# Up projection of an encoder block with its weights stationary, 64 columns at a time

## The chip, the cores and the metric

The kernel runs on the 8 cores of one Trainium2 chip, four cores on each of two dies. Each core computes 64 of the 512 tokens and needs no result of another. The time is device microseconds of the slowest core; lower is better. The profile shows one execution, on its slowest core, core 2.

## The reference

One block of a streaming encoder, float32, `D_MODEL` 1024, 512 tokens, `D_FF` 4096: attention over a window and an RWKV-7 recurrence, merged, and then the feed-forward part that the change touches:

```python
    x = x + rms_norm((merged @ w_out).astype(x.dtype), post_mix_g)

    hf = rms_norm(x, pre_ffn_g)
    ff = jnp.square(jax.nn.relu(hf @ w_ff_up)) @ w_ff_down
    return x + rms_norm(ff.astype(x.dtype), post_ffn_g)
```

## The kernel before, in words

Activations of the own 64 tokens lie transposed in SBUF: `hf` is (128 channels, 8 blocks of channels, 64 tokens), `f` the same with 32 blocks. The large projections are cut into 25 *jobs* of up to 512 output columns. The jobs of the up projection are `UP_J` = 15 to 22, those of the down projection `DOWN_J` = 23 and 24. The weights of a job come in *panels*: from `BB_J` on a panel is 4 blocks of 128 rows by 512 columns, 1 MB. An up job has two panels, a down job eight.

SyncE issues the panel DMAs in order of their number (`panel`, L302). The 40 panels from `BB_J` on share 16 buffers; panel n of these goes out once the semaphore `panel_mm` says that panel n-16 has been used. So the sixteen `w_down` panels follow into the buffers that the sixteen `w_up` panels held: up panels 8 to 15 (in this count) are held by buffers `panel_179` to `panel_186` of the listings, 16 to 23 by `panel_171` to `panel_178`.

TensorE's program for a job (`panel_mm`, L509) has the activations stationary: block kc of `hf`, 128 rows by 64 tokens, is loaded into one half of the array's columns, and 512 weight columns stream past it. Even kc go to PSUM partitions 0 to 63, odd kc to 64 to 127. The bank of job j is 6 + j % 2. The result is two partial sums, tokens on the partitions, so ScalarE copies the bank to SBUF (`evict`, L882) and four more matmuls with the constant `fold` add the halves and turn the block back to channels on partitions (`combine`, L524) in bank 5. `run` writes the fold of job j behind the panels of job j+1. Two jobs, 1,024 columns, fill bank 5; ScalarE then takes relu of it into `rl` (L1154), and VectorE squares that into an eighth of `f` at a time, two up jobs to each (L1524). Every float32 matmul stands in the trace as two records, each with its weight load.

The order on an engine is the order in which its program is written; semaphores join the engines. `job_ev` counts evicted jobs and is what lets job j+2 use the bank of job j; `cmb_free` says that bank 5 has been read; `comb_mm` counts folds.

Lines that serve as comparison: L711 (attention's product with V) and L847 (the transposition of the recurrence's output) have 128 rows, 64 stationary and 64 streamed columns, and alternate between the column halves; L811 (the recurrence's product with its state) has the same size and stays on one half; L838 and L839 do two matmuls on one half and then two on the other.

Of the kernel before, what the change touches and what calls it, by code (L numbers as in the profile page):

```python
# [20 lines left out]
ACT = mybir.ActivationFunctionType  # L21
# [3 lines left out]
P = 128  # L25
T = 512
D = 1024
KC = D // P
CH = 64
# [32 lines left out]
Q_J, GD_J, R_J, GA_J, GB_J, BA_J, BB_J, OUT_J, UP_J, DOWN_J = 0, 2, 3, 5, 7, 9, 11, 13, 15, 23  # L62
# [3 lines left out]
PK, PKT = 2, 4  # L66
# [3 lines left out]
def build(nc, xT, w_in, cols, sinks, onehot, rel_bias, wdec, waaa, wgate, w_br, w_out, w_up, w_down, out):  # L70
    sems = {}

    def S(name):
        if name not in sems:
            sems[name] = nc.alloc_semaphore(name)
        return sems[name]

    def after(engine, name, value):

        if value > 0:  # L80
            engine.wait_ge(S(name), value)
# [3 lines left out]
    def at_kib(name, shape, kib, dt=F32):  # L85
# [84 lines left out]
    yc, ysq, yB, xown, mix, x1, hf = (at_kib(n, [KC, CH], 10 + 2 * i) for i, n in enumerate(  # L170
        ("yc", "ysq", "yB", "xown", "mix", "x1", "hf")))
    rl = [at_kib(f"rl{i}", [KC, CH], 24 + 2 * i) for i in range(2)]
# [14 lines left out]
    def bank(b, n=1):  # L187
        return PS[:, T * b:T * (b + n)]
# [18 lines left out]
    def v8(ap):  # L207
        return ap.rearrange("p (m t) -> p m t", m=KC)
# [32 lines left out]
    first_panel = [sum(jobs[i][3] // job_pk[i] for i in range(j)) for j in range(NJOB + 1)]  # L241
# [5 lines left out]
    def panel_slot(n):  # L247

        if n < TAIL:
            return ring[n % RING], S(f"panel_in{n % RING}"), n // RING  # L250
        k = (n - TAIL) % len(tail)
        return tail[k], S(f"tail_in{k}"), (n - TAIL) // len(tail)
# [214 lines left out]
    def _(pe):  # L467
        mm, tr = nc.tensor.matmul, nc.tensor.transpose
# [58 lines left out]
        def run(*js, behind=None, last=True):  # L527

            for j in js:
                for i, n in enumerate(range(first_panel[j], first_panel[j + 1])):  # L530
                    panel_mm(n)
                    if behind is not None and i == min(KC // job_pk[j], 4) - 1:
                        combine(behind)
                behind = j
            if last:
                combine(behind)
# [62 lines left out]
        for g in range(2):  # L599
            for kc in range(KC):  # L600
                r = mm(bank(0)[:, P * g:P * g + P], kvw[:, kc, P * g:P * g + P], hown[:, kc, :], start=(kc == 0),
                       stop=(kc == KC - 1))
        for kc in range(KC):
            r = mm(bank(0)[:, 2 * P:3 * P], hown[:, kc, :], kvw[:, kc, 2 * P:], start=(kc == 0), stop=(kc == KC - 1))
# [6 lines left out]
        for i, (hh, C) in enumerate(head_half):  # L611
# [13 lines left out]
            for oo in range(2):  # L625
                for mm_ in range(4):
                    for e in range(2):
                        o = (e + oo) % 2
                        m = 4 * hh + mm_
                        c0 = P * (4 * e + mm_)  # L630
                        r = mm(ps[64 * o:64 * o + 64, c0:c0 + P],  # L631
                               atl[64 * e:64 * e + 64, m, P * C + CH * o:P * C + CH * o + CH],
                               bk[64 * e:64 * e + 64, m, 2 * C + o, :], start=True, stop=True)
# [4 lines left out]
            for mm_ in range(4):  # L638
                r = tr(bank(4)[:, P * mm_:P * mm_ + P], atl[:, 4 * hh + mm_, P * C:P * C + P], ident[:])
# [44 lines left out]
        for mm_ in range(4):  # L684
            for hh in range(2):
                m = 4 * hh + mm_
                for e in range(2):
                    r = mm(bank(2 + hh)[64 * e:64 * e + 64, :].rearrange("p (a s) -> p a s", s=P)[:, mm_, :],
                           q[64 * e:64 * e + 64, m, :], kd[64 * e:64 * e + 64, hh, :], start=True, stop=True)
# [40 lines left out]
        for u, (pair, k, s) in enumerate(units):  # L730
# [14 lines left out]
            else:  # L745
# [4 lines left out]
                for hh in range(2):  # L750
# [3 lines left out]
                    for x in range(32):  # L754
                        h, n, i = 8 * hh + x // 4, x // 2 % 2, x % 2
                        o, half = (i + s) % 2, (n + i) % 2
                        rows, cols_ = slice(64 * o, 64 * o + 64), slice(64 * half, 64 * half + 64)
                        r = mm(bank(2 * i, 2)[cols_, CH * h:CH * h + CH], RA[2 * pair + i][rows, h, cols_],  # L758
                               XT[rows, 2 * pair + i, h, :], start=True, stop=True)
# [15 lines left out]
        for m in range(KC):  # L775
            ms_ = slice(P * m, P * m + P)
            mm(bank(7)[:, CH * m:CH * m + CH], wg[:, 0, ms_], sg[:, 0, :], start=True, stop=False)
            r = mm(bank(7)[:, CH * m:CH * m + CH], wg[0:GDN - P, 1, ms_], sg[0:GDN - P, 1, :], start=False, stop=True)
# [25 lines left out]
        for c in range(NCH):  # L804
            for hh in range(2):
# [3 lines left out]
                for i in range(8):  # L809
                    h = 8 * hh + i  # L810
                    r = mm(bank(3 + hh)[0:64, CH * i:CH * i + CH], UL[c // 2][c % 2][:, h, :], SV[c % 2][:, h, :],  # L811
                           start=True, stop=True)
# [3 lines left out]
            for hh in range(2):  # L816
# [3 lines left out]
                for i in range(8):  # L820
                    h = 8 * hh + i
                    r = mm(bank(3 + hh)[0:64, CH * i:CH * i + CH], BK[c % 2][:, h, :], UV[c % 2][:, h, :], start=True,  # L822
                           stop=True)
# [19 lines left out]
        for m in range(KC):  # L843
            if m % 4 == 0:
                pe.wait_ge(S("yn"), m // 4 + 1)
            for e in range(2):
                r = mm(bank(3 - m // 4)[64 * e:64 * e + 64, CH * m:CH * m + CH], yc[:, m, :], ident[:, 64 * e:64 * e + 64],  # L847
                       start=True, stop=True)
# [10 lines left out]

        square_sum(0)  # L860
        square_sum(1)
        run(*range(UP_J, DOWN_J + 2))
        square_sum(2)

    @block.scalar
    def _(act):
        A = nc.scalar.activation

        def w_hi(n):
# [4 lines left out]
            after(act, "slab_mm", n - 1)  # L874
            A(whi[:, n % 2], raw[:, n % 2], ACT.Copy).then_inc(S("w_hi"), 1)  # L875

        def evict(j):
            k, ncol = job_rows[j], jobs[j][2]

            act.wait_ge(S("panel_mm"), first_panel[j + 1])  # L880
            after(act, "comb_mm", j - 1)
            A(ytmp[j % 2][0:k, 0:ncol], bank(6 + j % 2)[0:k, 0:ncol], ACT.Copy).then_inc(S("job_ev"), 1)  # L882


# [262 lines left out]
            A(half(sqo, i), half(x1, i), ACT.Square).then_inc(S("sq_own"), 1)  # L1147
        own_root(1)
        for u in range(4):
            evict(UP_J + 2 * u)  # L1150
            evict(UP_J + 2 * u + 1)
            act.wait_ge(S("comb_mm"), UP_J + 2 * u + 2)
            after(act, "f", u - 1)
            A(rl[u % 2][:], v8(bank(5)), ACT.Relu).then_inc(S("rl"), 1)  # L1154
            act.wait_ge(S("rl"), u + 1)
            act.sem_inc(S("cmb_free"), 1)
        evict(DOWN_J)
        evict(DOWN_J + 1)
        for i in range(2):
            act.wait_ge(S("comb_mm"), DOWN_J + i + 1)  # L1160
            A(half(sqo, i), combined(i), ACT.Square).then_inc(S("sq_own"), 1)  # L1161
        own_root(2)

# [430 lines left out]
```

## Time and profile before

| | |
|---|---|
| Time, three runs | 500.64, 501.7, 504.16 us (median 501.7) |
| Profiled execution | its slowest core, core 2, has a span of 501.6 us; no other time is given for it |
| TensorE busy | 429.7 us (86%) |
| VectorE, ScalarE busy | 234.2 us (47%), 157.3 us (31%) |
| HBM read, written | 78.22 MB, 1.05 MB |
| Chain that ended last | PE 64%, DVE 18%, DMA 10% |

A busy TensorE is not one at its peak, because a matmul's record includes its way through the array. The chain is followed back from the last instruction: at each step to what released it. The slices cut the span into 40 equal parts of 12.5 us; the up projection begins at 413.88 us, in slice 34, and the down projection runs to 493 us, in slice 40.

### The profile page before, as it was taken

The numbers are of one execution on the slowest core, as the hardware profiler recorded it, in microseconds if no ns is written. First come the engines' busy times: TensorE is split into PE (matmuls) and PEld (weight loads), VectorE is DVE, ScalarE is ACT, GpSimd is POOL, SyncE is SP. The second block draws the span as 40 slices with busy tenths as digits, with TensorE's granted clock in tenths as the row PEclk, the third lists the DMA queues.
The fourth block names the chain that finished last, engine by engine and source line by source line (L and its number), as shares of the span: only waits on it lengthen the run. The fifth ranks groups of instructions, "written<-read, shape, count | busy, mean of one in ns | idle before, by whom it ended". The sixth has DMA issues, their size and how long they took to land.

```text
span 501.6 us, 9949 instructions; the slowest of 8 cores (492.8 to 501.6 us)
## 1 busy us (share of the span) xinstructions
PE 429.7 (86%) x4374; PEld 291.0 (58%) x4374; DVE 234.2 (47%) x357; ACT 157.3 (31%) x260; POOL 55.5 (11%) x94
## 2 busy tenths in 40 slices
PE   0398999889999979739999989999987959999674
PEld 0175777667676643338778757899974433443221
DVE  3768667567847999966223212244423150100003
ACT  4636444634441200640320112266520120210001
POOL 8111112100100002650000000011200000000000
PEclk9999999989999989958999977799985988999998
DMA  8836475232007169911472332760039999999970
GB/s 199 183 65 133 129 194 159 58 85 84 0 8 207 23 165 255 271 53 44 129 211 98 103 112 86 223 221 2 3 86 308 308 320 300 312 315 322 313 281 24
DMA packets 61242, 80.19 MB, mean 160 GB/s; under 512 B 7632, under 2 KB 29552, under 8 KB 61200
## 3 DMA queue, kind: packets, MB, share of 16 engines
q1 hardware_dynamic: 58272, 77.31, 53.0%
q10 hardware_dynamic: 2928, 2.26, 2.4%
q8 instruction: 34, 0.56, 0.5%
q14 instruction: 8, 0.07, 0.0%
HBM read 78.22 MB, written 1.05 MB: 158 GB/s over the span
## 4 chain that ended last, share of the span: by engine, by line
PE 64%; DVE 18%; DMA 10%; ACT 4%; issue 3%; SPq 0%; DVEq 0%; ACTq 0%
PE PS L509 17%; PE PS L472 13%; PE PS L671 8%; DMA panel<-w_down 6%; PE PS L524 4%; PE PS L811 3%; PE PS L822 3%; DVE stmp L1314 2%; PE PS L631 2%; PE PS L758 2%; DVE Tt L1290 2%; DVE XX L1333 2%; DMA xs<-xT 2%; DMA raw<-w_in 2%; DVE XS L1317 2%
## 5 line engine op out<-in xcount | busy, mean ns | idle before, releaser
L472 PE MATMUL PS<-r1h,whi 128*128 128x512 f32 x136 | 56.1, 412 | 11.2 <-DVE r1l L1187 6.1
L472 PE MATMUL PS<-r1h,wlo 128*128 128x512 f32 x136 | 54.9, 404 | 0.0
L472 PE MATMUL PS<-r1l,whi 128*128 128x512 f32 x136 | 54.8, 403 | 0.0
L882 ACT ACTIVATE ytmp<-PS 128x512 f32<-128x512 f32 (+2 forms) x25 | 14.6, 584 | 126.9 <-PE PS L509 126.4
L509 PE MATMUL PS<-ring,hown 128*64 128x128 f32 (+3 forms) x252 | 48.3, 419 | 3.3 <-DMA ring<-w_in 3.3
L472 PEld LDWEIGHTS PS<-r1h,whi 128*128 128x128 f32 x136 | 26.7, 196 | 25.9 <-issue 19.6
L509 PE MATMUL PS<-panel,f 128*64 128x512 f32 x128 | 30.1, 601 | 10.0 <-DMA panel<-w_down 10.0
L509 PE MATMUL PS<-panel,hf 128*64 128x512 f32 x128 | 30.4, 621 | 1.7 <-issue 1.7
L524 PEld LDWEIGHTS PS<-fold,ytmp 128*128 128x128 f32 x176 | 23.5, 210 | 11.8 <-issue 9.7
L509 PEld LDWEIGHTS PS<-ring,hown 128*64 128x64 f32 (+1 forms) x252 | 17.6, 139 | 21.6 <-issue 16.0
L472 PEld LDWEIGHTS PS<-r1h,wlo 128*128 128x128 f32 x136 | 26.6, 196 | 5.9
L472 PEld LDWEIGHTS PS<-r1l,whi 128*128 128x128 f32 x136 | 26.7, 196 | 5.3
L524 PE MATMUL PS<-fold,ytmp 128*128 128x64 f32 x176 | 26.3, 300 | 0.7 <-ACT ytmp L882 0.7
L671 PE MATMUL PS<-XX,Asc 64*64 64x64 f32 (+1 forms) x512 | 16.7, 221 | 11.0 <-DVE lg L1344 10.9
L509 PEld LDWEIGHTS PS<-panel,f 128*64 128x64 f32 x128 | 8.4, 136 | 29.3 <-issue 18.0
L1488 DVE TENSOR_REDUCE ssq<-sqo 128x64 f32<-128x256 f32 x6 | 3.4, 588 | 46.0 <-ACT sqo L1161 37.7
L671 PEld LDWEIGHTS PS<-XX,Asc 64*64 64x64 f32 (+1 forms) x512 | 14.6, 135 | 15.4 <-issue 14.9
L1524 DVE TENSOR_TENSOR f<-rl 128x512 f32<-128x512 f32 x4 | 2.8, 692 | 40.2 <-ACT rl L1154 40.2
L1197 DVE TENSOR_TENSOR wlo<-raw,whi 128x1024 fp32r<-128x1024 f32 x17 | 20.7, 1219 | 0.6 <-ACT whi L875 0.6
L1435 DVE TENSOR_TENSOR S<-PS,SV 64x512 f32<-64x512 f32 x14 | 9.5, 679 | 21.3 <-PE PS L822 21.3
L509 PEld LDWEIGHTS PS<-panel,hf 128*64 128x64 f32 x128 | 9.2, 143 | 17.3 <-issue 16.9
L671 PEld LDWEIGHTS PS<-Q,XX 64*64 64x64 f32 (+1 forms) x512 | 14.5, 130 | 7.5 <-issue 7.4
(235 smaller groups left out, 753.7 us busy)
## 6 DMA issues: line engine op xcount, KB each, us to landing
ring<-w_in SPq DMA_DIRECT2D x32, 512.0 KB, 5.8
panel<-w_up SPq DMA_DIRECT2D x16, 1024.0 KB, 19.0
panel<-w_down SPq DMA_DIRECT2D x16, 1024.0 KB, 17.0
raw<-w_in SPq DMA_DIRECT2D x17, 512.0 KB, 5.2
ring<-w_br SPq DMA_DIRECT2D x8, 512.0 KB, 3.8
panel<-w_br SPq DMA_DIRECT2D x4, 1024.0 KB, 8.4
panel<-w_out SPq DMA_DIRECT2D x4, 1024.0 KB, 13.8
xs<-xT SPq DMA_DIRECT2D x4, 512.0 KB, 8.2
```

Of the source, the lines that this page charges most:

```text
L472: r = mm(bank(bank_), w[:, n % 2, kc, :], x[:, kc, :], start=(kc == 0 and k == 0), stop=(kc == KC - 1 and k == 2))
L509: r = mm(acc[rows, cs], lhs(kc), buf[:, i, cs], start=(kc < step), stop=(kc >= kcs - step and q1 == 4))
L524: r = mm(bank(1 if j in LATE_HALF else 5)[0:m, c0:c0 + CH], ytmp[j % 2][0:k, i:i + m], rhs, start=True, stop=True)
L631: r = mm(ps[64 * o:64 * o + 64, c0:c0 + P], atl[64 * e:64 * e + 64, m, P * C + CH * o:P * C + CH * o + CH], bk[64 * e:64 * e + 64, m, 2 * ...
L671: r = mm(bank(2 * s + hh)[out_, n * i:n * i + n], lhsT, rhs, start=True, stop=True)
L758: r = mm(bank(2 * i, 2)[cols_, CH * h:CH * h + CH], RA[2 * pair + i][rows, h, cols_], XT[rows, 2 * pair + i, h, :], start=True, stop=True)
L811: r = mm(bank(3 + hh)[0:64, CH * i:CH * i + CH], UL[c // 2][c % 2][:, h, :], SV[c % 2][:, h, :], start=True, stop=True)
L822: r = mm(bank(3 + hh)[0:64, CH * i:CH * i + CH], BK[c % 2][:, h, :], UV[c % 2][:, h, :], start=True, stop=True)
L882: A(ytmp[j % 2][0:k, 0:ncol], bank(6 + j % 2)[0:k, 0:ncol], ACT.Copy).then_inc(S("job_ev"), 1)
L1197: TT(wlo[:, n % 2], raw[:, n % 2], whi[:, n % 2].bitcast(F32), SUB).then_inc(S("w_lo"), 1)
L1290: nc.vector.transpose(Tt[rows].rearrange("p q e -> p (q e)")[:, 1056 * hh:1056 * hh + 1024], Asc[rows, :, 8 * hh:8 * hh + 8, c0:c0 + 32].r ...
L1314: TT(prod, by_problem[:, :, 0:i, i].unsqueeze(2).to_broadcast([P, NBLK, i, i]), XS[:, 0, :, 0:i, 0:i].rearrange("p b j c -> p b c j"), M_) ...
```

## The change

Each up job now has the weights stationary. For each of its four groups of 128 output columns, and each of the 8 blocks of channels, two matmuls load 64 weight columns each, one into each half of the array's columns, and the 64 tokens of `hf` stream past them. All 8 blocks add up in the same PSUM place, so channels come out on the partitions and no half has to be added. The even job of a pair fills columns 0 to 255 or 256 to 511 of the bank by its parity, and the pair's bank is 6 + u % 2. Evictions and folds of the eight up jobs fall away, and relu reads bank 6 or 7. Before its first matmul a job waits for both of its panels (and, in the first pair, for both halves of `hf`); before a pair's first matmul it waits until relu has read the bank two pairs back. Both panels are given free in the last column group. ScalarE adds 2 to `job_ev` after each relu, and `combined_by` corrects the counts of folds.

```diff
--- before.py
+++ after.py
@@ -859,7 +859,24 @@
 
         square_sum(0)
         square_sum(1)
-        run(*range(UP_J, DOWN_J + 2))
+        for u in range(4):
+            after(pe, "rl", u - 1)
+            for j in (UP_J + 2 * u, UP_J + 2 * u + 1):
+                bufs = [panel_slot(first_panel[j] + p)[0] for p in range(2)]
+                for p in range(2):
+                    _, arrived, uses = panel_slot(first_panel[j] + p)
+                    if u == 0:
+                        pe.wait_ge(S("hf"), p + 1)
+                    pe.wait_ge(arrived, 16 * (uses + 1))
+                for m in range(4):
+                    at = CH * (4 * (j % 2 == 0) + m)
+                    for kc in range(KC):
+                        for o in (0, 64):
+                            r = mm(bank(6 + u % 2)[o:o + 64, at:at + CH], bufs[kc // PKT][:, kc % PKT, P * m + o:P * m + o + 64],
+                                   hf[:, kc, :], start=(kc == 0), stop=(kc == KC - 1))
+                        if m == 3 and kc % PKT == PKT - 1:
+                            r.then_inc(S("panel_mm"), 1)
+        run(DOWN_J, DOWN_J + 1)
         square_sum(2)
 
     @block.scalar
@@ -874,11 +891,15 @@
             after(act, "slab_mm", n - 1)
             A(whi[:, n % 2], raw[:, n % 2], ACT.Copy).then_inc(S("w_hi"), 1)
 
+        def combined_by(j):
+
+            return j + 1 if j < UP_J else min(j + 1, UP_J) + max(0, j + 1 - DOWN_J)
+
         def evict(j):
             k, ncol = job_rows[j], jobs[j][2]
 
             act.wait_ge(S("panel_mm"), first_panel[j + 1])
-            after(act, "comb_mm", j - 1)
+            after(act, "comb_mm", combined_by(j - 2))
             A(ytmp[j % 2][0:k, 0:ncol], bank(6 + j % 2)[0:k, 0:ncol], ACT.Copy).then_inc(S("job_ev"), 1)
 
 
@@ -1147,17 +1168,16 @@
             A(half(sqo, i), half(x1, i), ACT.Square).then_inc(S("sq_own"), 1)
         own_root(1)
         for u in range(4):
-            evict(UP_J + 2 * u)
-            evict(UP_J + 2 * u + 1)
-            act.wait_ge(S("comb_mm"), UP_J + 2 * u + 2)
+            act.wait_ge(S("panel_mm"), first_panel[UP_J + 2 * u + 2])
             after(act, "f", u - 1)
-            A(rl[u % 2][:], v8(bank(5)), ACT.Relu).then_inc(S("rl"), 1)
+            A(rl[u % 2][:], v8(bank(6 + u % 2)), ACT.Relu).then_inc(S("rl"), 1)
             act.wait_ge(S("rl"), u + 1)
+            act.sem_inc(S("job_ev"), 2)
             act.sem_inc(S("cmb_free"), 1)
         evict(DOWN_J)
         evict(DOWN_J + 1)
         for i in range(2):
-            act.wait_ge(S("comb_mm"), DOWN_J + i + 1)
+            act.wait_ge(S("comb_mm"), combined_by(DOWN_J + i))
             A(half(sqo, i), combined(i), ACT.Square).then_inc(S("sq_own"), 1)
         own_root(2)
```

On TensorE, where the up projection ends and the down projection begins (`hf` and `f` are the activations, `ytmp` the evicted bank), before:

```order
L524 MATMUL PS<-fold,ytmp_108 128x64 [waits cmb_free,job_ev]
L524 MATMUL PS<-fold,ytmp_108 128x64 x3
L509 MATMUL PS<-panel_177,hf 64x512 [waits tail_in6,job_ev]
L509 MATMUL PS<-panel_177,hf 64x512 x3
L509 MATMUL PS<-panel_178,hf 64x512 [waits tail_in7]
L509 MATMUL PS<-panel_178,hf 64x512 x3
L524 MATMUL PS<-fold,ytmp_109 128x64 [waits cmb_free,job_ev]
L524 MATMUL PS<-fold,ytmp_109 128x64 x3
L509 MATMUL PS<-panel_179,f 64x512 [waits tail_in8,f,job_ev]
L509 MATMUL PS<-panel_179,f 64x512 x3
L509 MATMUL PS<-panel_180,f 64x512 [waits tail_in9,f]
L509 MATMUL PS<-panel_180,f 64x512 x3
```

and now, the last 40 matmuls of the last up job and the first of the down projection:

```order
L875 MATMUL PS<-hf,panel_178 64x64 x8
L875 MATMUL PS<-hf,panel_177 64x64 x8
L875 MATMUL PS<-hf,panel_178 64x64 x8
L875 MATMUL PS<-hf,panel_177 64x64 x8
L875 MATMUL PS<-hf,panel_178 64x64 x8
L509 MATMUL PS<-panel_179,f 64x512 [waits tail_in8,f,job_ev]
L509 MATMUL PS<-panel_179,f 64x512 x3
L509 MATMUL PS<-panel_180,f 64x512 [waits tail_in9,f]
```

The folds between the jobs are gone, a job's first matmul waits for two panels, and the first down matmul still waits for `job_ev`, which ScalarE now raises after the last relu.

On ScalarE, the end of the up projection, before (`ytmp` is an eviction, `rl` the relu):

```order
L1154 ACTIVATE rl_165<-PS 128x512 [waits comb_mm]
L882 ACTIVATE ytmp_109<-PS 128x512 [waits rl,comb_mm,panel_mm]
L882 ACTIVATE ytmp_108<-PS 128x512 [waits comb_mm,panel_mm]
L1154 ACTIVATE rl_164<-PS 128x512 [waits f,comb_mm]
L882 ACTIVATE ytmp_109<-PS 128x512 [waits rl,comb_mm,panel_mm]
L882 ACTIVATE ytmp_108<-PS 128x512 [waits comb_mm,panel_mm]
L1154 ACTIVATE rl_165<-PS 128x512 [waits f,comb_mm]
L882 ACTIVATE ytmp_109<-PS 128x512 [waits rl,comb_mm,panel_mm]
L882 ACTIVATE ytmp_108<-PS 128x512 [waits comb_mm,panel_mm]
```

and now, the whole up projection and the evictions of the two down jobs:

```order
L1173 ACTIVATE rl_164<-PS 128x512 [waits panel_mm]
L1173 ACTIVATE rl_165<-PS 128x512 [waits rl,panel_mm]
L1173 ACTIVATE rl_164<-PS 128x512 [waits rl,f,panel_mm]
L1173 ACTIVATE rl_165<-PS 128x512 [waits rl,f,panel_mm]
L903 ACTIVATE ytmp_109<-PS 128x512 [waits rl,comb_mm,panel_mm]
L903 ACTIVATE ytmp_108<-PS 128x512 [waits comb_mm,panel_mm]
```

Four relus are what is left of twelve instructions, and they wait for `panel_mm`, where they waited for the folds.

## Rows read from the trace of the kernel before

**Rows 1.** Spans of the cores, with their mean granted TensorE clock.
```profile
core 2: 501.6 us, clock 0.929
...
core 5: 500.4 us, clock 0.908
```

**Rows 2.** The page's 40 slices of 12.5 us: busy share of the DMA engines, tenths.
```profile
DMA  8836475232007169911472332760039999999970
```

**Rows 3.** Chain of waits, core 2: start us, us, what.
```profile
413.88 8.47 PE PS L509 x32
422.35 1.04 PE PS L524 x8
423.38 3.58 PE PS L509 x16
...
456.87 17.25 DMA panel<-w_down
...
476.18 14.96 DMA panel<-w_down
...
491.19 1.96 PE PS L509 x8
```

**Rows 4.** TensorE's down projection: a timeline row; the page's group (idle time, its cause).
```profile
463.94 1.94 PE L509 MATMUL PS<-panel,f 128*64 128x512 f32 x8 [1.21 <-DMA panel<-w_down]
...
L509 PE MATMUL PS<-panel,f 128*64 128x512 f32 x128 | 30.1, 601 | 10.0 <-DMA panel<-w_down 10.0
```

**Rows 5.** The DMA queue's timeline at 425, and issue to landing of its two issues before.
```profile
423.17 2.12 SPq L302 DMA_DIRECT2D panel<-w_up  x1
425.33 5.69 SPq L302 DMA_DIRECT2D panel<-w_down  x1
...
DMA to landing us min/median/max: 18.5/18.7/19.0
```

**Rows 6.** Timelines of ScalarE (two rows) and VectorE around the up projection.
```profile
418.95 0.60 ACT L882 ACTIVATE ytmp<-PS 128x512 f32<-128x512 f32 x1 [6.22 <-PE PS L509]
...
428.04 0.60 ACT L1154 ACTIVATE rl<-PS 128x512 f32<-128x512 f32 x1 [5.06 <-PE PS L524]
...
413.35 0.76 DVE L1500 TENSOR_TENSOR hf<-hf,rst 128x256 f32<-128x256 f32 x2
```

**Rows 7.** Windows, core 2: us, PE busy (records), granted clock, DMA share, GB/s.
```profile
383.60:385.30 1.70, 1.70 (x32) 0.50 0.97 313
372.50:380.40 7.90, 7.90 (x40) 0.50 0.96 293
386.00:389.40 3.40, 3.40 (x10) 0.50 0.97 282
389.50:394.60 5.10, 5.10 (x25) 1.00 1.06 320
...
417.00:435.00 18.00, 18.00 (x94) 1.00 0.99 303
...
453.00:471.00 18.00, 13.76 (x66) 1.00 0.99 322
```

**Rows 8.** Timelines of L711, L811, L847, and each line's durations (ns min/median/max).
```profile
252.73 1.10 PE L711 MATMUL PS<-pT,vtok 128*64 128x64 f32 x32
...
327.13 2.08 PE L811 MATMUL PS<-SV,UL 128*64 128x64 f32 x32
...
383.58 1.98 PE L847 MATMUL PS<-ident,yc 128*64 128x64 f32 x32 [3.07 <-DVE yc L1467]
...
L711 PE MATMUL PS<-pT,vtok x32: 219/222/222, 252.7 to 253.6; 128*64 128x64 f32 x32
...
L811 PE MATMUL PS<-SV,UL x256: 222/222/270, 327.1 to 368.4; 128*64 128x64 f32 x128
...
L847 PE MATMUL PS<-ident,yc x32: 314/314/369, 383.6 to 385.2; 128*64 128x64 f32 x32
```

**Rows 9.** TensorE timeline of core 6, its last down panel.
```profile
489.13 2.33 PE L509 MATMUL PS<-panel,f 128*64 128x512 f32 x8 [0.24 <-DMA panel<-w_down]
```

## The prediction

> **What bounds the kernel now.** I read the spans of the cores first, to see which core sets the time, then the 40 slices, the chain of waits over the last quarter, and the timelines of TensorE, the DMA queue and ScalarE where the up projection runs. Core 2 is the slowest, 501.6 us, and it is the profiled one; core 5 comes next, 1.2 us earlier [rows 1]. From slice 31 to slice 38, 376 to 477 us, the 16 DMA engines are 90% busy or more [rows 2]: the sixteen panels of `w_up` and sixteen of `w_down`, 1 MB each, are a queue that does not run dry there. In the chain [rows 3] the reader is to see where the hand-over is: from 413.88 to 456.87 it names TensorE, matmuls and folds in turn, and from there on the landings of `w_down` panels, 17.25 and then 14.96 us, the last at 491.14. After that landing come 1.96 us of matmuls and the closing norm, 10.4 us to the end of the span. So the chain speaks for TensorE in the whole up projection, but it is followed back from the end through whichever panel was waited for last. What decides is whether TensorE arrives at that last panel early or late. It arrives early: from 463.94 on each panel's matmuls stand behind a wait for the DMA [rows 4]. A TensorE that reaches 457 seven microseconds sooner waits seven microseconds longer, unless the landings move.
>
> **Can the landings move?** A `w_down` panel is put into a buffer that an up panel held (16 buffers; panel n needs the release of panel n-16). The first one is issued at 425.33 [rows 5], and that is not a wait for a release: the queue's issues stand end to end, each taking 2 to 6 us, and the `w_up` panel issued at 423.17 lands 18.5 to 19.0 us later, so some five panels are under way at a time. Up job 0 had let its panels go by 418.95, when ScalarE reads its bank [rows 6]. The queue is thus limited by transfer, at 303 GB/s in 417 to 435 and 322 in 453 to 471 [rows 7], and not by buffers.
>
> **The change, part by part.** TensorE, up projection. Removed: 8 jobs of 8 matmuls 512 columns wide, 16 recorded instructions in 3.58 us a job at full clock, and 8 folds of 1.04 us a job, both in the chain [rows 3]; 4.62 us together. Added: 64 matmuls a job, 64 weight columns and 64 streamed, each two recorded instructions, on alternating column halves. Their price is nowhere in the up projection, but the same form stands elsewhere. L711 has 128 rows, 64 columns, 64 streamed, the halves in turn, at full clock: 32 records in 1.10 us, the last one 0.222 of it [rows 8], so (1.10-0.222)/31 = 28.3 ns a record, 56.6 a matmul. L847 has it too, with new weights for each pair, at clock 0.50: (1.98-0.314)/31 = 53.7 ns a record, 107.5 a matmul [rows 7, 8]. The other bound is L811: same shape, new weights each time, but always the same half, (2.08-0.222)/31 = 59.9 ns a record, 119.9 a matmul at full clock [rows 8]. I take 56.6: it has the alternation, and L847's 107.5 with fresh weights at half the clock is no more than the double of it, so the weight loads seem hidden behind the other half's stream. 119.9 stays the upper end. A job is then 64 x 56.6 = 3.63 us, against 4.62, 7.9 us less for eight.
>
> Start: both halves of `hf` are now waited for ahead of the first matmul (two VectorE instructions, 0.76 us together from 413.35 [rows 6]); the first used to start 0.15 us after the first half, so this one starts near 414.26 in place of 413.88: 0.4 us given back. Clock: job 0 ended at 418.93 in place of 3.58 us after 413.88, 1.4 us lost to the half clock that TensorE had after its pause; at 385.80 it was the same, 0.50 until 389.4 and then 1.00 [rows 7]. I charge the same 1.4. So job 0 ends at 414.26 + 3.63 + 1.4 = 419.3, and job 7 would begin at 441.1. It needs panels issued at 423.17 and before, the last of which lands at 442.1 [rows 5]; it waits 1 us and ends at 445.8.
>
> ScalarE: eight evictions go, and the four `rl` are read from banks 6 and 7 in turn, 0.60 us each [rows 6], by the order shown with the change. One new wait results: the first down job writes bank 7, which the last `rl` reads, and waits for it, about 0.75 us with nothing else to do on TensorE; behind it stand all the down matmuls. They start near 446.6, against 451.03 before. VectorE's squares follow `rl` as before; the last eighth of `f` is wanted only by the later down panels.
>
> Down projection: 16 panels at 1.79 us and one fold. Panels land every (491.14-463.9)/9 = 3.03 us, so TensorE catches up at once and waits for each panel from there. The last one starts when it lands. Between 446.6 and 493.1 it has 28.6 + 1.0 us of work, so it waits 16.9 us in place of the 10.0 of now [rows 4]: the time saved turns into waiting.
>
> The queue on the other side of the change: a panel is now released in the last of the four column groups of its job, not when its four slabs are through, and two panels must be there before a job starts. Panels 8 and 9 go free by 419.3, wanted at 425.33: 6 us of room. The last panel goes free at 445.8, wanted at 476.18 [rows 3]: 30 us. In between the room grows, since a job of two panels takes 3.63 us and two of the fifteen issues from 425.33 to 476.18 take 6.8. The delay of a release costs nothing as long as that room is there; without it each us late would be a us at the end. The instruction stream grows by 832 matmuls and 832 weight loads, some 0.1 MB beside 80 MB.
>
> Sum on core 2: 0 (matmuls and folds, hidden behind the landings) + 0 (releases, 6 us of room) + 0 (new waits, 4 us earlier than before even so) = 0. The profiled span is 501.6 us and the median of the runs shown is 501.7, so I carry nothing over between them. Bounds for what is left: `w_up` came at 303 GB/s while TensorE streamed panels densely, `w_down` at 322 while it waited; if the stream were eased by the change, 30 us at some 4% more would be 1.2 us less, and as much more if 1,024 weight loads disturb it. The other cores gain little. On core 6 the eight records of a panel take 2.33 us, where core 2's take 1.94, and yet its last panel too is waited for, 0.24 us [rows 4, 9]: a core with the slower matmuls is nearly bound by TensorE, and the change gives it room, but not an earlier last landing.
>
> **Rivals.** (a) *The halves do not overlap and weight loads show* (slower). Place: the 512 matmuls of the up projection. Price: L811's 119.9 ns, a job of 7.67 us. From which point it decides: TensorE must reach the last panel by 491.14. Without the jobs it needs 414.26 + 0.75 + 16 x 1.79 + 1.04 + 1.4 = 446.1 to the end of the matmuls, now at 493.15; 47.1 us are left for eight jobs, 5.88 a job, 92 ns a matmul. At 119.9 the matmuls end at 507.5, the kernel at 516. Against it: L711. For it: L711 uses one weight block for four matmuls in turn on both halves, though each still loads it.
> A rule of the Trainium skill stands on this side: TensorE: Matmul & The Clock Gate, under "Wait — 56ns, not 53.3ns?", says that where hardware decode is off the sequencer spends about 62 ns on each MATMUL and binds when the array's work is shorter. By it 1,024 records would take 63.5 us and the kernel would end near 518. The 28.3 ns a record of L711 speaks against it here.
>
> (b) *The clock stays at 0.50 through the up projection* (slower). The nearest sign is 372.5 to 380.4, where L838 and L839, 64 columns wide and two at a time on the same half, keep TensorE busy all the time at clock 0.50 [rows 7]. Those leave one half empty; the new ones do not. Price: a job of 6.88 us, 107.5 ns a matmul, above the 92: matmuls end at 446.1 + 55.0 = 501.1, the kernel at 509.5.
>
> (c) *The saved time reaches the end* (faster). The chain's TensorE share speaks for it, the waits of [rows 4] against it: 501.6 - 7.9 + 0.4 + 0.7 = 494.8. It needs landings that were held back by TensorE, which the room in the queue excludes on core 2.
>
> (d) *The change does less than it says.* The listing of TensorE shows no fold between the up jobs and that of ScalarE eight evictions fewer, so no chance is left for it.
>
> **Chances and numbers.** No change 0.86; (a) 0.04; (b) 0.05; (c) 0.05. The time is that of the likeliest, 501.4 (0.2 under the profile's span for the eased stream). Range 498.8 to 505.5: the case's own spread (runs of 500.64 to 504.16, and 1.2 us either way for the stream), with the other cases, 14 in 100, left out. About 1%, 5 us, is what a measurement of this kernel tells from no change. Faster 0.05, within 0.86, slower 0.09.
>
> **What would show it.** In the changed kernel: 1,024 records of the new line, 28 to 29 ns apart, in 31 to 32 us from 414.3; evictions of `panel` jobs down by eight; waits for `w_down` of 16 to 18 us in place of 10.0; the last landing within 1 us of 491, given the same times ahead of 413.88; the tail from it 10.4 us. A record spacing over 46 ns, a clock of 0.50 past 418, or down panels that TensorE takes without waiting to the last would prove the sum wrong, as would gaps between the queue's issues after 419.

## The result, and the profile after

The changed kernel is slower. Its first comparison gave a ratio to the kernel before of 1.0171 (95% interval 1.0108 to 1.0233), medians 513.1 and 501.4 us; a second one, with more executions (e10 below), gave 1.0068 (1.0025 to 1.0112), 510.0 and 503.1 us. The medians hold some executions in which one die ran slower, 536 us at worst; the ratios leave those out. Both intervals lie above 1, so the loss is real; the two measurements put it at 1.7% and at 0.7%. Forecast were no change, 501.4 us, and a range up to 505.5 us.

The page of the profiled execution, on its slowest core, now core 4 (granted clock in tenths, the DMA engines' busy share, the queue that brings TensorE's instructions, the new matmuls, the down projection):

```profile
span 506.3 us, 11594 instructions; the slowest of 8 cores (496.5 to 506.3 us)
...
PE 429.6 (85%) x5206; PEld 311.5 (62%) x5206; DVE 234.6 (46%) x357; ACT 152.6 (30%) x252; POOL 55.3 (11%) x94
...
PEclk9999999979999989958999999799968969987886
DMA  7836464133006168801472334900089999999900
...
q8 instruction: 41, 0.67, 0.6%
...
L875 PE MATMUL PS<-hf,panel 128*64 128x64 f32 x1024 | 38.4, 247 | 15.7 <-issue 13.5
...
L509 PE MATMUL PS<-panel,f 128*64 128x512 f32 x128 | 34.1, 700 | 0.7 <-ACTq L1175 0.7
```

There are 832 matmul records more than before, and as many weight loads. The 1,024 new ones take 38.4 us and have 15.7 us of idle time before them, of which 13.5 are "issue", time in which TensorE waited for nothing that the profile shows. The down projection's matmuls, which waited 10.0 us for `w_down` before [rows 4], wait for no panel at all now. The DMA slices are full up to slice 38 as they were [rows 2], and granted clocks of 6 and 7 tenths stand among the 9s of the up projection.

The chain of waits through the up projection, answering to [rows 3] (start us, us, what):

```profile
409.64 9.07 PE PS L875 x225
418.71 0.60 issue
419.31 3.95 PE PS L875 x127
423.26 4.72 issue
427.99 5.50 PE PS L875 x127
433.49 0.97 issue
434.45 3.94 PE PS L875 x127
438.40 1.29 issue
439.69 3.95 PE PS L875 x128
443.64 2.67 issue
446.31 3.95 PE PS L875 x127
...
461.57 0.60 ACT rl L1173
...
462.27 21.24 PE PS L509 x80
483.51 1.22 PE PS L524 x8
484.72 12.79 PE PS L509 x48
```

The reader is to see the rhythm: 127 or 128 records, then a pause of 0.6 to 4.7 us, six times, 13.5 us in all. And from 462.27 on TensorE never stops: the last panels lie in SBUF before it wants them, and the end of the kernel is TensorE's. The first pause comes after 225 records, and a job has 128, so the pauses are not at the jobs' boundaries. One matmul record and its weight load are two instructions, so 128 of each are 256. The instruction queue carried 0.67 MB in 41 packets, 16 KB each, 7 packets more than before for 1,664 more instructions. That is about 240 to a packet, so a packet can be a block of 256 instructions at 64 bytes.

What the clock did meanwhile, in windows of the same core (us, then busy us and records of TensorE, its weight loads, VectorE, ScalarE, GpSimd; granted clock, DMA share, GB/s):

```profile
428.00:431.40 3.40, 3.40 (x71) 3.40 (x72) 0.00 (x0) 0.00 (x0) 0.00 (x0) 0.55 1.02 352
...
439.70:443.60 3.90, 3.90 (x128) 3.80 (x127) 0.00 (x0) 0.00 (x0) 0.00 (x0) 1.00 0.95 305
...
453.50:460.00 6.50, 6.50 (x128) 6.41 (x127) 0.00 (x0) 0.00 (x0) 0.00 (x0) 0.54 0.99 320
462.30:483.40 21.10, 21.10 (x80) 6.39 (x80) 0.60 (x1) 0.60 (x1) 0.00 (x0) 0.81 0.85 301
```

128 records take 3.9 us at clock 1.00 and 6.5 us at 0.54. After the pause of 4.7 us (to 427.99) the clock is 0.68 in the first us and 0.50, 1.2 GHz, in the two after it; after that of 3.2 us (to 453.47) it is 0.50 from 453.5 to 458. It is below full clock for 3 to 4 us in the first case and for over 5 us in the second.

### The profile page after: what moved, and what is told of

The parts are those of the page before. It is cut to its first block, busy times and chain, and to the rows that moved or that the text cites. A ratio compares the mean times of both kernels' runs of the same rounds, so it can differ in the third digit from the quotient of the medians.

```text
span 506.3 us, 11594 instructions; the slowest of 8 cores (496.5 to 506.3 us)
## 1 busy us (share of the span) xinstructions
PE 429.6 (85%) x5206; PEld 311.5 (62%) x5206; DVE 234.6 (46%) x357; ACT 152.6 (30%) x252; POOL 55.3 (11%) x94
## 4 chain that ended last, share of the span: by engine, by line
PE 72%; DVE 17%; issue 6%; ACT 3%; DMA 2%; SPq 0%; DVEq 0%; ACTq 0%
PE PS L472 16%; PE PS L509 16%; PE PS L671 8%; PE PS L875 8%; PE PS L811 3%; PE PS L524 3%; PE PS L822 2%; DVE stmp L1334 2%; PE PS L631 2%; PE PS L758 2%; DVE Tt L1310 2%; DMA xs<-xT 2%; DVE XX L1353 2%; PE PS L798 2%; PE PS L794 2%
## 5 line engine op out<-in xcount | busy, mean ns | idle before, releaser
L509 PE MATMUL PS<-ring,hown 128*64 128x128 f32 (+3 forms) x252 | 48.3, 419 | 4.0 <-DMA ring<-w_in 3.7
L875 PE MATMUL PS<-hf,panel 128*64 128x64 f32 x1024 | 38.4, 247 | 15.7 <-issue 13.5
L875 PEld LDWEIGHTS PS<-hf,panel 128*64 128x64 f32 x1024 | 37.3, 162 | 16.8 <-issue 14.5
L903 ACT ACTIVATE ytmp<-PS 128x512 f32<-128x512 f32 (+2 forms) x17 | 9.8, 578 | 106.1 <-PE PS L509 106.1
L509 PE MATMUL PS<-panel,f 128*64 128x512 f32 x128 | 34.1, 700 | 0.7 <-ACTq L1175 0.7
L509 PEld LDWEIGHTS PS<-ring,hown 128*64 128x64 f32 (+1 forms) x252 | 17.9, 139 | 22.0 <-issue 18.8
L509 PEld LDWEIGHTS PS<-panel,f 128*64 128x64 f32 x128 | 10.3, 157 | 22.6 <-issue 21.7
L524 PEld LDWEIGHTS PS<-fold,ytmp 128*128 128x128 f32 x112 | 15.3, 215 | 5.6 <-issue 3.4
L892 ACT ACTIVATE whi<-raw 128x1024 fp32r<-128x1024 f32 x17 | 17.9, 1051 | 0.9 <-DMA raw<-w_in 0.9
L1173 ACT ACTIVATE rl<-PS 128x512 f32<-128x512 f32 x4 | 2.4, 598 | 51.8 <-PE PS L875 51.8
## 6 DMA issues: line engine op xcount, KB each, us to landing
panel<-w_out SPq DMA_DIRECT2D x4, 1024.0 KB, 13.5
```

The lines of the kernel that those rows point to most:

```text
L509: r = mm(acc[rows, cs], lhs(kc), buf[:, i, cs], start=(kc < step), stop=(kc >= kcs - step and q1 == 4))
L524: r = mm(bank(1 if j in LATE_HALF else 5)[0:m, c0:c0 + CH], ytmp[j % 2][0:k, i:i + m], rhs, start=True, stop=True)
L875: r = mm(bank(6 + u % 2)[o:o + 64, at:at + CH], bufs[kc // PKT][:, kc % PKT, P * m + o:P * m + o + 64], hf[:, kc, :], start=(kc == 0), sto ...
```

## The experiments

The theory after this profile: TensorE runs out of instructions. Its blocks of 256 come over the same 16 DMA engines as the panels; under panel traffic a block takes longer to come than the 3.8 us in which the new form uses one up. In the numbers below, "pauses" is TensorE's idle time put down to "issue" from 398 us to the end, the median of the eight cores of the profiled execution; where the first up job is in the old form 1.7 us of it are its wait for `hf`. "Up" is the time from the start of the first up matmul to the start of the last, "landing waits" TensorE's waits for `w_down`, both also the median core. For e8 the table has the ratio alone.

| kernel | up, us | pauses | landing waits | ratio to before (95%) |
|---|---|---|---|---|
| before | 37.2 | 1.7 | 3.4 | |
| changed | 52.5 | 14.4 | 0 | 1.017 (1.011 to 1.023) |
| e10 changed, again | 51.6 | 14.8 | 0 | 1.007 (1.003 to 1.011) |
| e1 changed, no panels from the last up landing on | 38.5 | 4.2 | 23.7 | one run, 516.5 us beside 500.5 |
| e2 before, cut in 64 columns | 53.2 | 12.0 | 0 | 1.012 (1.008 to 1.017) |
| e3 before, cut in 128 columns | 37.4 | 1.7 | 8.0 | 1.003 (1.000 to 1.007) |
| e4 first pair changed | 39.1 | 1.7 | 5.3 | 0.999 (0.996 to 1.003) |
| e12 pairs 0 and 2 changed | 41.5 | 4.2 | 3.9 | 1.003 (0.999 to 1.006) |
| e11 pairs 0 and 1 changed | 43.5 | 6.8 | 1.5 | 0.999 (0.995 to 1.003) |
| e8 the same, another chip | | | | 0.993 (0.989 to 0.998) |
| e5 changed, two panels under way | 50.1 | 13.2 | 2.4 | 1.012 (1.006 to 1.018) |
| e6 before, two under way | 36.8 | 1.7 | 12.9 | 1.013 (1.007 to 1.019) |
| e7 changed, three under way | 53.2 | 15.6 | 0 | one run, 507.3 us beside 507.6 |
| e9 changed, panels in 1 KB elements | 53.2 | 15.4 | 0 | 511.6 us at best, beside 503.1 |

### e1: the panels' traffic stopped in the middle of the up projection

```diff
         for n in range(first_panel[GD_J], first_panel[NJOB]):
+            if n == first_panel[DOWN_J]:
+                sp.wait_ge(S("panel_mm"), n)
```

> The changed kernel, but the DMA queue sends no w_down panel before all eight up jobs are through, so that after the last w_up panel has landed (about 23 us into the up projection) no panel traffic runs beside it. Theory 1 (instruction supply): the changed kernel pauses after each 127 or 128 records because the next 16 KB block of TensorE's instructions comes over the same DMA engines as the panels. Then the pauses of the first half stay (about 0.6 to 5 us each) and those after the last w_up landing vanish (under 0.3 us): a block of 128 records takes 3.8 us there and the next follows at once. Theory 2 (TensorE itself, its sequencer or its weight loads, needs a break every so many instructions): the pauses stay the same in both halves. Theory 3 (the pauses are waits for panels or semaphores): they would sit at job boundaries. The whole is longer by both theories, some 30 us, because the down panels start late.

The timeline of TensorE on core 1, the slowest (start us, us, engine, line, what, records, the idle time before and what ended it; L877 is the new matmul, L511 the down projection):

```profile
417.47 3.95 PE L877 MATMUL PS<-hf,panel 128*64 128x64 f32 x127 [0.41 <-issue]
426.41 5.71 PE L877 MATMUL PS<-hf,panel 128*64 128x64 f32 x128 [5.00 <-issue]
432.40 16.09 PE L877 MATMUL PS<-hf,panel 128*64 128x64 f32 x544 [0.28 <-issue]
456.12 6.08 PE L511 MATMUL PS<-panel,f 128*64 128x512 f32 x16 [7.63 <-DMA panel<-w_down]
```

Two windows of the same core (TensorE's busy time and records, granted clock, DMA share, GB/s):

```profile
408.00:433.00 25.00, 19.31 (x500) 0.76 0.79 259
433.00:448.50 15.50, 15.48 (x532) 1.00 0.02 4
```

While the last `w_up` panels came, there were three pauses, up to 5.0 us. From 433 on the engines carried 4 GB/s in place of 259, and 544 records, more than four blocks, ran in 16.09 us without a pause at clock 1.00, (16.09 - 0.22)/543 = 29.2 ns a record. TensorE's instructions are the same: theory 2 would have kept the pauses. Theory 3 falls too, since the job boundaries within the 544 records show nothing. The whole took 516.5 us, 16 more than before and not the 30 that was expected: the down panels, held back, set the end, with 23 us of waits for them. The hold stops the panels on all eight cores at once, so e1 does not tell this core's DMA engines from the chip's memory traffic.

### e2 and e3: the same number of instructions without the swap, and half of it

The kernel before, each 512-column matmul cut (`{W}` is 64 in e2, 128 in e3; the tokens stay stationary and are loaded again for each piece):

```diff
+            if UP_J <= j < DOWN_J:
+                for i2 in range(0, pk, 2):
+                    for c in range(0, ncol, {W}):
+                        for i in (i2, i2 + 1):
...
+                            r = mm(acc[rows, c:c + {W}], lhs(kc), buf[:, i, c:c + {W}], start=(kc < 2 and c == 0), ...
```

> The kernel before, with each 512-column matmul of the up projection cut into eight of 64 columns, the tokens still stationary, evictions and folds kept: as many matmul and weight-load records per job as the changed kernel has (128 and 128), and 8 of each more for the folds, but no swapped operands. Theory 1 (instruction supply): pauses after each 128 records as in the changed kernel, 2 us on average and 13 to 18 us in all, slower than before by 1% to 3%, like the change or somewhat worse, since the folds come on top. Rival (the swap itself costs: panels read through the weight path while DMA writes them): records 28 to 30 ns apart without pauses, an up projection of 29 + 8 us of folds as before, and the same time as before.

> The kernel before, with each 512-column matmul of the up projection cut into four of 128 columns: half the instructions of the cut in eight (64 matmul and 64 weight-load records a job and 16 for the folds), the same array work. Theory 1: a block of 256 instructions lasts 8 us, longer than the 4 to 8 us that a block took to come in the changed kernel, so pauses are few, under 3 us in all, and the time is within 1% of before, w_down panels still waited for at the end. Rival (every further instruction costs something of its own): half of what the cut in eight costs.

e2's timeline on its slowest core, core 5 (L511 the cut matmuls, L533 the fold):

```profile
436.49 1.62 PE L511 MATMUL PS<-panel,hf 128*64 128x64 f32 x49 [0.94 <-issue]
438.04 1.10 PE L533 MATMUL PS<-fold,ytmp 128*128 128x64 f32 x8
439.07 2.31 PE L511 MATMUL PS<-panel,hf 128*64 128x64 f32 x70
442.87 1.91 PE L511 MATMUL PS<-panel,hf 128*64 128x64 f32 x58 [1.49 <-issue]
444.71 1.10 PE L533 MATMUL PS<-fold,ytmp 128*128 128x64 f32 x8
445.75 2.02 PE L511 MATMUL PS<-panel,hf 128*64 128x64 f32 x61
```

The pauses are there without any swapped operand, and they have moved into the jobs: 49 + 70 records, 58 + 61 records, each 119 from pause to pause with 8 of a fold between, 127 pairs of instructions again. The pauses are 12.0 us in all, a little under the 13 to 18 that were expected. It costs 1.2%, between the two measurements of the change. So weights or tokens stationary is not the question. e3 does the same array work in half the instructions; its slowest core, core 1 (waited for: us, times, longest us):

```profile
PE PS L518 <- DMA panel<-w_down: 10.3, 10, 1.9
...
PE PS L511 <- issue: 2.5, 2, 1.7
```

Besides the 1.7 us for `hf` one pause of 0.8 us is left, and the panels are waited for again. Half the instructions cost not half but next to nothing: the up projection takes 37.4 us, 0.2 more than before, where the cut in 64 columns takes 16 more. The ratio alone, 1.003 (1.000 to 1.007), would not rule out half of e2's 1.2%. An instruction has hardly a price of its own here; running out of them has. In e3 a block of 256 lasts 8.3 us (144 instructions in a job of 4.68), in the change 3.8. Under traffic the changed kernel's blocks began, on core 4, at 419.31, 427.99, 434.45, 439.69 and 446.31, so one came every 5.2 to 8.7 us. That is the measured time of a block, and both kernels stand where it puts them.

### e4, e8, e10, e11, e12: how much of it fits under the landings

e4 changes the first pair alone, e8 and e11 the first two, e12 pairs 0 and 2; e10 is the whole change again.

```diff
-        for u in range(4):
+        for u in range(1):
             after(pe, "rl", u - 1)
...
-        run(DOWN_J, DOWN_J + 1)
+        run(*range(UP_J + 2 * 1, DOWN_J + 2))
```

> The change for the first pair of up jobs alone; the six other up jobs are those of the kernel before, with evictions and folds. One to two pauses fall into the two jobs. Theory (TensorE had room: it was early at the last panel by the waits of 10 us): up to 10 us lost on TensorE shows nowhere; one or two pauses of 1 to 5 us are hidden, the time is the same as before within 1%, and waits for w_down stand at the end of the down projection. Rival (each pause reaches the end, because it also delays the DMA queue): slower by about a quarter of the change, 1.5 to 3 us.

e4's slowest core (core 2), the first pair and the down projection:

```profile
419.25 9.18 PE L875 MATMUL PS<-hf,panel 128*64 128x64 f32 x225 [2.19 <-DVE hf L1526]
429.93 1.15 PE L875 MATMUL PS<-hf,panel 128*64 128x64 f32 x31 [1.50 <-issue]
431.80 8.55 PE L509 MATMUL PS<-panel,hf 128*64 128x512 f32 x32 [0.73 <-ACTq L1181]
...
481.98 1.94 PE L509 MATMUL PS<-panel,f 128*64 128x512 f32 x8 [0.55 <-DMA panel<-w_down]
```

One pause of 1.50 us, then the old form, and panels waited for at the end. As expected the time is the same, 0.999.

> The change for the first two pairs of up jobs, the other four jobs as before. The first pair alone changed nothing measurable. If TensorE's room is what decides (the changed kernel needs 52 us for its up projection where 37 to 38 were needed before and about 47 are allowed by the working of the prediction), half the change adds about 7 us and stays within the room: the same time as before within 1%, the last w_down panels still waited for, at least on most cores. Rival (each pause costs the end something, also through the delay of the DMA queue): slower by half of the change, 0.8%, 4 us.

e8 measured 0.993: within the 1% that was expected, but 0.7% faster with an interval clear of 1. It was therefore run again beside the whole change and a spread version:

> The changed kernel again, beside the next two on the same chip, for a comparison that does not mix chips. Expected: slower than before by 1% to 2.3%, as in its first measurement (1.017).

> The change for the first two pairs alone, again. It measured 0.993 (0.989 to 0.998) of before on a chip where before took 507.6 us. If the gain is real (the first jobs work on panels that have landed already, so on cores whose end TensorE sets, the saved folds count), 0.990 to 0.998 here too; if the queue's landings set the end on this chip, 0.997 to 1.003.

> The change for pairs 0 and 2, pairs 1 and 3 as before: as many new instructions as with pairs 0 and 1, but spread. A block of instructions can be fetched while an old pair of 9 us and 96 instructions runs. If what costs is the rate at which instructions are used, a new pair of 512 instructions after an old one begins with a full block and meets one or two pauses, as the first pair does, 4 pauses at most in all, as with pairs 0 and 1; so the same time as that within 0.5%. If pauses come only where blocks follow each other closely, one pause less in all and some 2 us less work on TensorE.

The gain did not come back: 0.999 on this chip, so nothing that beats the kernel before is established; whether e8's gain was its chip's or chance stays open. e10 gave 1.007, where 1.010 to 1.023 was expected. e12 is as e11 within the intervals. Its pauses are fewer, 4.2 us against 6.8, as the second expectation for it had it. Its timeline on core 1 (L878 new, L509 old form):

```profile
413.13 9.24 PE L878 MATMUL PS<-hf,panel 128*64 128x64 f32 x225 [2.19 <-DVE hf L1529]
424.07 1.15 PE L878 MATMUL PS<-hf,panel 128*64 128x64 f32 x31 [1.70 <-issue]
425.95 8.48 PE L509 MATMUL PS<-panel,hf 128*64 128x512 f32 x32 [0.73 <-ACTq L1184]
434.36 2.00 PE L524 MATMUL PS<-fold,ytmp 128*128 128x64 f32 x16
436.29 5.34 PE L878 MATMUL PS<-hf,panel 128*64 128x64 f32 x174
443.90 2.66 PE L878 MATMUL PS<-hf,panel 128*64 128x64 f32 x82 [2.27 <-issue]
```

Each new pair runs into one pause. From the first to the second there are 31 + 32 + 16 + 174 = 253 records, two blocks: the boundary between them, some 50 records into the second new pair, went by without a pause, because the old pair of 9 to 10 us had given its block the time to come: a packet of the instruction queue begins at 428.2 us, within it. From e4 over e12 and e11 to e10 the landing waits shrink as the up projection gets longer, 5.3 us at 39.1, 3.9 at 41.5, 1.5 at 43.5, 0 at 51.6, and of these four the ratio leaves 1 only where they are 0. That is the room of TensorE, measured on the median core.

### e5, e6, e7, e9: what a block of instructions waits for

```diff
+            if n >= TAIL + 8:
+                _, came, used = panel_slot(n - 2)
+                sp.wait_ge(came, 16 * (used + 1))
             sp.dma_start(buf[:, :, 0:ncol], ...
```

> The changed kernel with at most two panels under way: from the ninth of the 40 panels on, the DMA queue sends panel n only when panel n-2 has landed (five or six are under way in the changed kernel). Theory 1a (a fetch of 16 KB of instructions stands in line behind the panel data already queued on the same DMA engines): the wait shrinks with the line, from blocks that come 4 to 7 us after they are asked for to about 2, under the 3.8 us that a block lasts, so the pauses of the up projection go from 13 to 20 us a core to under 4, and the kernel returns to the time of before, 498 to 504 us, if two panels keep the engines busy. Theory 1b (the fetch only shares bandwidth with whatever panel traffic there is): the engines are as busy as before, so the pauses and the time stay as in the changed kernel, 508 to 513.

> The control for the last one: the kernel before with the same limit of two panels under way. It has about one block of instructions in 13 us of up projection and no pauses. Both theories: the same time as before within 1% if two panels keep the DMA engines busy (slices at 0.9 or more, about 310 GB/s); slower by what the rate loses if they do not, which then has to be taken off the run with the changed kernel too.

> The changed kernel with at most three panels under way. Theory 1a: pauses between those of two under way and those of the changed kernel, some 5 to 10 us a core. Theory 1b: 13 to 20 us as in the changed kernel.

One window each, with the columns of e1's windows, on the slowest core. First e5, then the changed kernel:

```profile
380.00:480.00 100.00, 76.78 (x1220) 0.80 0.95 293
380.00:480.00 100.00, 78.78 (x1224) 0.84 0.98 323
```

and the control, e6, then the kernel before:

```profile
380.00:480.00 100.00, 81.74 (x416) 0.93 0.94 278
380.00:480.00 100.00, 83.91 (x427) 0.92 1.00 314
```

And e5's waits on core 6 (L878 is the new matmul):

```profile
PE PS L878 <- issue: 12.5, 7, 3.3
```

The pauses hardly moved: 13.2 us with two panels under way, 15.6 with three, 14.4 with five or six; 1a is out. A long line of panels is not what the block waits behind. e6, the control, is 1.3% slower than the kernel before: two panels do not fill the engines, 278 GB/s in place of 314, and 293 in place of 323 with the change. e5 with the change in it is 1.2% slower, no more than e6. The landings are later, and e5's panels are waited for again, 2.4 us on the median core; so the pauses seem hidden once more, the same room seen from the other side. e7 was run once and was as fast as the kernel before on that chip, 507.3 us beside 507.6, with 15.6 us of pauses; one execution does not settle why.

e9 sends each panel as two DMAs of 256 columns:

```diff
+            if n >= TAIL:
+                for c in (0, ncol // 2):
+                    sp.dma_start(buf[:, :, c:c + ncol // 2], src[:, k:k + pk, c0 + c:c0 + c + ncol // 2]).then_inc(arrived, 16)
+                return
```

> The changed kernel with each of the 40 panels sent as two DMAs of 256 columns: twice the elements, half as long (1 KB in place of 2 KB). Depth in panels did not matter (two, three or five under way: 12 to 20 us of pauses a core in all three). Theory 1c (a fetch stands behind a fixed number of elements that each DMA engine has taken up already): the pauses fall to about half, 6 to 10 us a core. Theory 1d (it gets its share of a busy engine's time, whatever the elements): 13 to 20 us, or more, because 1 KB elements keep the engines busier for the same bytes.

TensorE's waits on e9's slowest core, core 0 (L879 is the new matmul):

```profile
PE PS L879 <- issue: 19.2, 7, 3.2
```

19.2 us on this core, 15.4 on the median core: 1c falls.

The traces also show the blocks themselves. This is the row of the instruction queue on core 4 of the changed kernel, in the window from 425.7 to 426.8 us, within the pause that ends at 427.99; the windows from 423.2 to 425.7 and from 426.8 to 428 have no such row:

```profile
q8 instruction: 1, 0.02, 5.5%
```

and on core 1 of e1, from 433.4 to 434.8, with no panel on the engines:

```profile
q8 instruction: 1, 0.02, 4.9%
```

A share of 5.5% of 16 engines' 1.1 us is 0.97 us of one engine, and 4.9% of 16 engines' 1.4 us is 1.10 us. Once it has begun, a packet of 16 KB takes no longer under traffic than without it. On core 4 TensorE goes on 1.2 to 1.5 us after the end of such a packet, and so it is on all eight cores: each of the 53 pauses in the up projection of the changed kernel ends 1.2 to 1.6 us after one. That the pauses are waits for blocks of instructions is therefore read from the trace, and not from the counts alone. What traffic stretches is the time before a packet begins: from TensorE's start on one block to the packet of the next it is 2.9 to 6.4 us on core 4, and 1.1 us in e1 (432.40 to 433.54), where the whole block is there within 3.8 us. Why a packet begins so late beside panels stays open, since neither the depth nor the size of the elements moved it.

## Why the prediction was wrong

**The bound.** Right for core 2 of the kernel before: `w_down`'s landings set its end, and work taken from TensorE would have become waiting. e3, e4 and e12 bear it out, with landing waits of 3.9 to 8.0 us on the median core and times within 0.3% of before. It does not hold for every core. In the same execution cores 4 to 7 waited for `w_down` for 0 to 0.7 us in all. Core 4 had none; its last fourteen down panels run like this:

```profile
454.45 17.04 PE L509 MATMUL PS<-panel,f 128*64 128x512 f32 x64
...
472.64 12.83 PE L509 MATMUL PS<-panel,f 128*64 128x512 f32 x48
```

Such a core has nothing to hide an added us behind. Core 4's up projection went from 40.1 to 51.9 us with the change, and its span from 494.3 to 506.3.

**The price of the new matmuls.** 28.3 ns a record was taken from L711; e1's unpaused stretch has 29.2: for eight jobs that is 29.9 us in place of 29.0. That is near L711's spacing and far from the 59.9 of L811, so the loads are hidden behind the other half's stream, as argued. Rival (a) did not occur. Nor did the 62 ns a MATMUL that the Trainium skill gives for a sequencer with hardware decode off (TensorE: Matmul & The Clock Gate, "Wait — 56ns, not 53.3ns?") bind here, at 29.2 ns a record. The loss that came has another mechanism.

**The term that failed: the instruction stream.** The prediction costed it at nothing, "some 0.1 MB beside 80 MB", by its bytes. What counts is the time in which a block must be there, and beside the panels it was late. On core 4 the up projection took 51.9 us (409.64 to 461.57) where 32 were forecast. 29.9 are the records at full clock and 13.5 the pauses. Of the other 8.5, most are records at lower clocks: 9.07 us for the first 225, 5.50 for 127 and 6.5 for 128, where 6.8, 3.9 and 3.9 would do. The saving of 7.9 us turned into a loss of 15, from 37.2 to 52.5 us on the median core. Half of it could be read from the rows. The new rate is 256 records and loads in 3.8 us, and the page of before lists an instruction queue of 34 packets and 0.56 MB, 16 KB each, beside 4,374 matmul records and as many loads, 257 to a packet. How long a block takes to come beside panels no row of before shows. L711, from which the price came, has 32 records, a quarter of a block: it shows the array's pace and cannot show the supply's. Nor can L811 or L847.

The Trainium skill has the mechanism, in Runtime: NRT & Kernel Launch, under "Instruction fetch mechanics": each engine's instructions are refilled in 16 KiB blocks of 256 by a DMA queue of the sequencer's own, and the cost of crossing a boundary is "mostly hidden". The blocks agree with the trace, 127 to 128 pairs from pause to pause; "mostly hidden" holds for e3 and for e1's second half. For 256 instructions in 3.8 us beside 300 GB/s of panels it does not, and there the measurement decides.

**The room.** 92 ns a matmul, 5.88 us a job, 47.1 us in all, was worked out for core 2 at full clock. It sorts the runs the right way: 51.9 is beyond it, and the kernel ended on TensorE; 41.5 and 43.5 us are within, and the median core still waited for panels. It was too wide for a core like core 4, though. Sixteen down panels took 21.24 + 12.79 = 34.0 us at clock 0.81 where 28.6 were counted. With core 2's start and last landing that leaves an estimate of 41.7 us for the up jobs, and core 4 of the kernel before, at 40.1, had no wait left. [rows 9] had shown that pace, and the prediction mentioned it without making a term of it.

**Releases and added waits.** The 0 held, but the room that it stood on did not. On core 4 the last `w_down` panel was issued at 471.22, 9.7 us after the last up job and not 30, and the queue never stopped. On core 2 some panels went out just as their buffer was released, and the queue stood for 1.3 us once (443.07 to 444.37). That cost nothing at the end, since no core of the changed kernel waited for a `w_down` panel. The wait of the first down job for the last relu is 0.73 us on core 4 (to 462.27), close to the 0.75 forecast; the first old-form job behind a new pair waits as long in e4 and e12.

**The rivals and chances.** Slower had 0.09, for two mechanisms, neither of which occurred as named. (b), the half clock, occurred in pieces, behind the longer pauses: 0.54 and 0.55 in the windows above.

## What to carry to other kernels

Before cutting matmuls into smaller ones, work out how long the stretch takes to use 256 instructions, and set it against how long a block of 256 takes to come while the DMA engines are full. Here a block of TensorE's came every 5.2 to 8.7 us, and the stretch that used one in 8.3 us (e3) lost next to nothing, the one that used one in 3.8 us lost 13.5 us in pauses. A short burst of the same form elsewhere gives the array's price only. When the trace shows idle "issue" time after equal numbers of records that do not fit the loops, count instructions; and either change only as much as the engine's room hides, or put work with few instructions between. e12's spread pairs had 2.6 us less of pauses than e11's, and the same time.

## What was not expected of the hardware

Instruction blocks come late beside data: with the engines at 300 GB/s a block came every 5.2 to 8.7 us, though its packet took about 1 us of its engine either way, and neither two in place of five or six panels under way nor 1 KB in place of 2 KB elements changed the pauses much (13.2 and 15.4 us beside 14.4). With the engines idle more than four blocks followed each other at 3.8 us each without a pause. And the longer pauses cost twice: after those of 4.7 and 3.2 us the mean granted clock was 0.55 over the next 3.4 us and 0.54 over the next 6.5.
